# Moving the recurrence chain to earlier units in the queues of ScalarE, VectorE and GpSimd

**Trace summary.** The page is one execution under the profiler, slowest core; times in us unless marked ns, Lnnn a source line. Parts: engine busy times, 40 slices in busy tenths (PEclk is TensorE's granted clock), DMA queues, the critical chain, the costliest instruction groups (busy, mean ns, idle before and its releaser), DMA issues.

```text
span 2065.9 us, 34148 instructions
## 1 busy us (share of the span) xinstructions
PE 1958.5 (95%) x11697; PEld 1855.7 (90%) x11697; DVE 1569.2 (76%) x2251; ACT 1072.6 (52%) x2053; POOL 404.9 (20%) x370
## 2 busy tenths in 40 slices
PE   6789999999997899999999999999999899999997
PEld 6778788788786689999999899999999899999997
DVE  6757868678689798778887977777777877777776
ACT  5555454654644555555555545444445544444443
POOL 2526637546476100100000001000000100000000
PEclk9989999999999999999999999999999999999999
DMA  6767686686774697767877887657767765555553
GB/s 185 204 192 227 195 260 203 197 265 199 218 234 134 186 335 248 238 203 246 268 247 223 287 273 211 193 173 234 230 183 242 248 201 175 178 174 175 177 176 125
DMA packets 368591, 442.17 MB, mean 214 GB/s; under 512 B 24640, under 2 KB 298592, under 8 KB 368448
## 3 DMA queue, kind: packets, MB, share of 16 engines
q1 hardware_dynamic: 366560, 434.64, 68.2%
q0 software_dynamic: 1888, 5.67, 0.8%
HBM read 346.00 MB, written 94.32 MB: 213 GB/s over the span
## 4 chain that ended last, share of the span: by engine, by line
PE 69%; DVE 11%; issue 7%; POOL 6%; ACT 3%; DMA 2%; SPq 0%; POOLq 0%; DVEq 0%; ACTq 0%
PE results L2112 20%; PE tail L2112 15%; PE scores_a L2112 15%; PE aux L2112 9%; PE results L1893 8%; DVE w_lo L1397 2%; DVE xc L1456 1%; DVE hn_lo L1544 1%; POOL prob L949 1%; PE aux L2016 1%; ACT w_hi L987 1%; POOL xrow L920 1%; POOL xrow L922 1%; POOL xrow L918 1%; DMA hacc<-h_scratch 1%
## 5 line engine op out<-in xcount | busy, mean ns | idle before, releaser
L1069 ACT ACTIVATE w_hi<-w_raw 128x512 fp32r<-128x512 f32 (+1 forms) x424 | 299.3, 729 | 335.8 <-PE results L2112 161.7
L1554 DVE TENSOR_TENSOR w_lo<-w_raw,w_hi 128x512 fp32r<-128x512 f32 (+1 forms) x424 | 341.8, 825 | 24.7 <-ACT w_hi L1069 24.5
L1893 PE MATMUL results<-xg_hi,w_hi 128*128 128x448 f32 (+1 forms) x560 | 211.5, 378 | 28.5 <-DVE w_lo L1397 21.9
L1893 PE MATMUL results<-xg_hi,w_lo 128*128 128x448 f32 (+1 forms) x560 | 201.1, 359 | 0.0
L1893 PE MATMUL results<-xg_lo,w_hi 128*128 128x448 f32 (+1 forms) x560 | 201.0, 359 | 0.0
L987 ACT ACTIVATE w_hi<-raw 128x1024 fp32r<-128x1024 f32 x110 | 116.5, 1059 | 162.2 <-PE results L1893 159.9
L1397 DVE TENSOR_TENSOR w_lo<-raw,w_hi 128x1024 fp32r<-128x1024 f32 x110 | 158.1, 1437 | 50.9 <-ACT w_hi L987 50.9
L2112 PE MATMUL results<-hn_hi,w_hi 128*128 128x348 f32 x576 | 187.1, 325 | 7.1 <-ACT held L1304 1.9
L2112 PE MATMUL results<-hn_hi,w_lo 128*128 128x348 f32 x576 | 185.1, 321 | 0.0
L2112 PE MATMUL results<-hn_lo,w_hi 128*128 128x348 f32 x576 | 185.1, 321 | 0.0
L2112 PE MATMUL scores_a<-hn_hi,w_hi 128*128 128x348 f32 x480 | 155.2, 323 | 0.5 <-DVE hn_lo L1544 0.4
(11 more groups left out here) (292 smaller groups left out, 5589.5 us busy)
## 6 DMA issues: line engine op xcount, KB each, us to landing
w_raw<-s_raw SPq DMA_DIRECT2D x120, 512.0 KB, 4.0
w_raw<-in_w_up SPq DMA_DIRECT2D x144, 256.0 KB, 4.1
w_raw<-in_w_down SPq DMA_DIRECT2D x144, 256.0 KB, 3.6
w_lo<-s_scratch SPq DMA_DIRECT2D x72, 512.0 KB, 4.2
w_hi<-s_scratch SPq DMA_DIRECT2D x144, 256.0 KB, 3.5
raw<-in_w_in SPq DMA_DIRECT2D x70, 512.0 KB, 5.0
s_raw<-xrow SPq DMA_DIRECT2D x46, 512.0 KB, 5.5
s_scratch<-w_lo SPq DMA_DIRECT2D x36, 512.0 KB, 5.3
```

The costliest lines, as they stand in the source:

```text
L1069: nc.scalar.activation(ring(w2_hi, u, ks[0], len(ks)), raw_slots(u, ks[0], len(ks)), ACT.Copy)\
L1554: nc.vector.tensor_tensor(w2_lo[u.s][:, PHYS[ks[0]]:PHYS[ks[0]] + len(ks), :], raw_slots(u, ks[0], len(ks)), ring(w2_hi.bitcast(F32), u, k ...
L1893: last = nc.tensor.matmul(out, wt, x(kx), start=(start and i == 0 and part == 0), stop=(stop and i == len(ks) - 1 and part == 2))
```

**Timings so far.**

- median of the runs: 2066.34 us
- the profiled execution: time, span: 2067.69 us, 2065.9 us
- TensorE busy, VectorE, ScalarE, GpSimd: 95%, 76%, 52%, 20% of the span
- granted TensorE clock, mean: 0.987 of full speed
- one mid block, 407.20 to 550.90 us: 143.70 us; TensorE 134.97, VectorE 105.78, ScalarE 79.33, GpSimd 81.24 busy
- the last block with the way into the MLP: about 551 to 744 us

**Computes.**

```python
xc = conv_b + sum(conv_w[j] * upad[:, j:j + t] for j in range(CONV_WIDTH))
...
r = jax.nn.sigmoid(jnp.einsum('bthi,hij->bthj', xh, wa).reshape(b, t, LRU_WIDTH) + ba)
i = jax.nn.sigmoid(jnp.einsum('bthi,hij->bthj', xh, wx).reshape(b, t, LRU_WIDTH) + bx)
log_a = -RG_C * r.astype(jnp.float32) * jax.nn.softplus(-lam.astype(jnp.float32))
a = jnp.exp(log_a)
bt = jnp.sqrt(-jnp.expm1(2.0 * log_a)) * (i * xc).astype(jnp.float32)
bt = bt.at[:, 0].add(a[:, 0] * h_prev.astype(jnp.float32))
_, h = lax.associative_scan(_lin_combine, (a, bt), axis=1)
...
lru_out = jax.nn.gelu(gt, approximate=True) * lru_h
h = x + jnp.concatenate([attn_out, lru_out], axis=-1) @ w_out
```

**Patch.** The places of the chain become named tuples. Exponential and tanh of a half stand together, behind the unit of the half's last gate; the Newton step moves from units 6 and 7 (counted without the lag) to 4 and 5, the square root from 8 to 6, the drive from 8 and 9 to 6 and 7, the scan from 9 and 10 to 8 and 9, the gelu from 9 to 8 (with a wait for the last take of its tile), and the mixing from 10 and 11 to 9 and 10. The last low part stays at units 12 and 13 where the lag is 1, and moves to 11 and 12 in mid blocks. In mid blocks GpSimd does one sum step behind its second product that stood before it.

```diff
-            "mid": {"start": (-2, -1, 0, 1), "ix0": (2, 3, 4), "ix1": (5,), "scan": (6, 7, 8), 0: (9,), 2: (10,), 3: (11,),
+            "mid": {"start": (-2, -1, 0, 1), "ix0": (2, 3), "ix1": (4, 5), "scan": (6, 7, 8), 0: (9,), 2: (10,), 3: (11,),
...
+EXPS, NEWTON, DRIVE, SCAN, MIXED, LOWS = (2, 4), (4, 5), (6, 7), (8, 9), (9, 10), (11, 12)
...
-                    if u - blk.lag in (5, 6):
-                        h = u - blk.lag - 5
+                    if u - blk.lag in EXPS:
+                        h = EXPS.index(u - blk.lag)
                         act.wait_ge(sig_done, blk.before(8) + 4 * h + 4)
...
-                    if u - blk.lag in (6, 7):
-                        h = u - blk.lag - 6
                         act.wait_ge(act_chain, chain.base + chain.n)
                         for j in (2 * h, 2 * h + 1):
                             nc.scalar.activation(tiles(rt, n)[:, j, :], tiles(rt, n)[:, j, :], ACT.Tanh,
...
-                    if u - blk.lag == 8:
+                    if u - blk.lag == NEWTON[1] + 1:
...
-                    if u - blk.lag == 9:
+                    if u - blk.lag == 8:
+                        act.wait_ge(freed, 2 + blk.before(USES) + 2 * LT)
                         nc.scalar.activation(flat(gT, n), flat(gT, n), ACT.Gelu_apprx_tanh).then_inc(gelu_done, 1)
...
-                    if u - blk.lag in (10, 11):
-                        h = u - blk.lag - 10
+                    if u - blk.lag in MIXED:
+                        h = MIXED.index(u - blk.lag)
                         act.wait_ge(mixed, blk.before(2) + h + 1)
...
-                    if u - blk.lag in (6, 7):
-                        h = u - blk.lag - 6
+                    if u - blk.lag in NEWTON:
+                        h = NEWTON.index(u - blk.lag)
...
-                    if u - blk.lag in (8, 9):
-                        h = u - blk.lag - 8
+                    if u - blk.lag in DRIVE:
+                        h = DRIVE.index(u - blk.lag)
...
-                    if u - blk.lag in (9, 10):
-                        h = u - blk.lag - 9
+                    if u - blk.lag in SCAN:
+                        h = SCAN.index(u - blk.lag)
...
-                    if u - blk.lag in (10, 11):
-                        h = u - blk.lag - 10
+                    if u - blk.lag in MIXED:
+                        h = MIXED.index(u - blk.lag)
...
-                    if u in (12, 13):
-                        h = u - 12
+                    if u - blk.lag in LOWS:
+                        h = LOWS.index(u - blk.lag)
```

**Effect.** The kernel needs nearly the same time, 0.21% more.

The changed kernel takes 2070.22 us, the median of 12 runs (2067.6 to 2073.62), against 2066.56 us before, of 12 runs too; the ratio is 1.0021, with a 95% interval of 1.0012 to 1.0029. It is slower, by some 3.7 us, where 14 us less were forecast. The profiled execution took 2070.24 us, with a span of 2068.4 us, 2.5 us more than that of before.

A forecast was written before the change was run, and what follows sets the result against it. TensorE should set the pace, but VectorE's queue was taken to hold the second half of each mid block's units; -18 (three mid blocks) - 2 (first) + 6 (last) = -14 us, giving 2052 us, range 2042 to 2064.

The forecast's parts named there:

- some 7 us are lost there: Mid blocks, end of unit 4 to end of unit 13: nine units need 43.8 us plus some 3, but take 53.8.
- 6 of the 7 us come back in each mid block: Mid blocks: the Newton step moves into VectorE's idle time and the rest is spread, giving 18 us in three blocks.
- GpSimd's second product holds VectorE a little at unit 5: Mid blocks: after the change this and the still long scans keep the gain at 6 of the 7 us.
- two more table loads per block cost nothing: Exponential and tanh at units 2 and 4 split the sigmoids; ScalarE's two more table loads fall in its idle time.
- the first block gives 2 us: First block: smaller tiles and a crowd similar to the mid blocks', so 2 us were forecast as gain.
- the last block loses 6 us: Last block: VectorE waits in the Newton step at unit 5 for GpSimd's first product; splits and a load of sums slip.
- The strongest way to the other side: Last block's wait costs some 16 us, mid blocks give 3 us each: 2073 us; slower by over 0.3% had chance 0.06.

**Why the prediction was wrong.**

Forecast were 2052 us, 14 us less than before, with 2042 to 2064 us as the range; the change made the kernel 3.7 us slower (2066.56 to 2070.22). A time within 0.3% of the one before had been given a chance of 0.18.

**The main cause.** The mid blocks, which should have paid for the change, gained 2 us in the trace instead of 18. What made the change slower and not faster is that the chain's last piece on ScalarE, the copy of the mixed half, moved with the chain to unit 9 and came to stand in front of the high split for unit 12. The copy waits for VectorE (9.91 us of idle time on ScalarE), the split waits behind it, and TensorE waits 2.75 us before unit 12 and then, in the third mid block, runs at the lower of its clock's two levels (0.51 granted over 3.4 us). Before, VectorE's scan made it wait 2.48 us at the same place, with the same slower clock: one holder went, another took its place. With the copy alone moved back behind the split, and nothing else, the kernel took 2061.16 us, 9.1 us less and inside the range. The rest of the 16 us that the mid blocks lack is not the copy's: the forecast for them was too high without it as well, as the second step below shows.

**The second cause.** The last block, for which a loss of 6 us was forecast, became 6.9 us longer, as VectorE waited 9.20 us in the Newton step for GpSimd. With its chain alone at its old place the kernel took 2065.0 us, 5.2 us less. With that and the mixing of the mid blocks (product, copy and low part) put back it took 2055.64 us.

Step by step:

- *That the second half of a mid block's units is held by VectorE's queue, and that some 7 us are lost there.* The loss was right in size. It was read as many late takes and splits; but in the third mid block one wait of 2.48 us and the slower clock behind it (the first ten steps from matmul to matmul took 3.69 us, where they take 2.17 us at the upper level) made up some 4 of the 7 us, and four waits of 0.17 to 0.99 us another 2.5. A loss with one holder is not given back in proportion to the work moved.
- *That 6 of the 7 us come back in each mid block.* This is the step that failed. VectorE's queue was followed piece by piece, ScalarE's only for its table loads. The trace before showed ScalarE waiting 11.30 us at this copy, with the split for unit 12 done ahead of it; one unit sooner, that wait falls on the split. The prediction put that wait at nothing. The size was wrong besides: even with the whole mixing put back the three mid blocks gave 9.7 us (430.0 to 420.3), a little over 3 each and half of the forecast. With the copy alone moved, TensorE still waited 3.5 us in these units of the third mid block: 1.06 us before the last gate products and 0.75, 0.22, 0.42 and 1.04 us before units 8, 10, 11 and 12. No run takes these waits apart.
- *That GpSimd's second product holds VectorE a little at unit 5.* It does, more than was thought: VectorE's first Newton operation of the second half took 2.54 us there while GpSimd ran its product, as against 0.63 us in the first half, and the take of unit 6 began 3.2 us after TensorE had made that unit's result (465.54 to 468.69). TensorE waited 0.20 us before unit 8 and no longer. With GpSimd's product alone made sooner, TensorE's wait before unit 12 stayed at 2.55 us and the kernel took 2068.04 us.
- *That two more table loads per block cost nothing, as ScalarE is idle.* Right as far as the trace tells: the stretch from the first take to that of unit 4 in the third mid block is 25.5 us with them (428.1 to 453.6) and was 25.8 us.
- *That the first block gives 2 us.* It gave 3.3 us, but this was a guess that came out: no wait was named for it, and no run alters the first block alone.
- *That the last block loses 6 us, since VectorE would wait in the Newton step for GpSimd's square sums.* Right: VectorE waited there for 9.20 us. The block lost 6.9 us in the trace, 2 to 6 us in three others with the same last block, and putting its chain back gave 5.2 us.
- *The strongest way to the other side*, the last block losing 16 us while GpSimd's loads hold the mid blocks to 3 each, had the right two places, but not ScalarE's copy. The outcome came from the mid blocks, which gave less than 1 us each on average, and not from a larger loss in the last block.

In the profiled executions the MLP, which the change doesn't touch, takes 2.1 us more (1337.7 and 1339.9). Of this 1.6 us lie at one place, near 1642 us: TensorE waits 2.2 us there in both, and only in the changed kernel does the clock fall. In the five kernels of the experiments it falls there too (0.93 granted between 1625 and 1650 us, as in the changed kernel; 1.00 before the change). Whether that comes from the changed moment of the wait or from chance stays open; one trace of the kernel before is too few.

**What to carry to other kernels.**

When a chain that crosses several engines is moved forward in their queues, follow each engine's queue and ask at each wait that moves what now stands behind it. A piece that waits for another engine may move past idle time for nothing, but in front of a split, a copy or a load that TensorE needs soon it hands its wait on; each engine's piece of the chain can be placed by itself, the consumer's later than the producer's. And where a stage loses time in one large wait, name what releases that wait and what would release it next, before the work elsewhere in the stage is counted as gain.

**What the runs showed of the hardware.**

A wait of TensorE of 2.48 to 2.75 us could cost some 1.6 times its length. After it the granted clock was 0.51 to 0.57 over the next 3.4 to 4 us in the traces of before and of the change (ten steps from matmul to matmul took 3.69 us in place of 2.17, as measured where the clock stayed up (209.27 to 211.44 us, changed kernel); some 1.5 us lost), while after a wait of 1.04 us, in the trace with the copy moved, it stayed at 1.00. It is not certain: in the first mid block of the changed kernel's trace a wait of 2.73 us had no lower clock behind it (1.00 over the next 3.8 us), and that block was 2.5 us shorter than before, where the second was 1.0 us longer and the third 0.5 us shorter.

ScalarE did not pass a waiting instruction: the split at 492.44 came right after the copy at 491.58, and with the copy put later it ran at 485.71, when unit 10 was done. The Trainium skill, "TensorE: Matmul & The Clock Gate", section "Architectural detail", says that ACT and DVE, which are ScalarE and VectorE, are strict FIFO: each takes its instructions in order. For ScalarE this trace agrees.

VectorE and GpSimd held one another up. Timelines of the changed kernel, VectorE and GpSimd at unit 5:

```profile
461.59 1.42 DVE L1397 TENSOR_TENSOR w_lo<-raw,w_hi 128x1024 fp32r<-128x1024 f32 x1 [0.47 <-ACT w_hi L988]
462.94 2.54 DVE L1583 TENSOR_SCALAR av<-av 128x896 f32<-128x896 f32 x1
...
461.89 3.11 POOL L939 TENSOR_TENSOR ix<-ix,xc 128x896 f32<-128x896 f32 x1
```

The same VectorE operation (`av<-av`) took 0.63 us in the half before, and GpSimd's product 2.13 us there. GpSimd's product starts while VectorE's low split runs (461.59 to 463.01); from that split's end to its own at 465.00 are 2.0 us, about what it takes alone. VectorE's next operation, which starts at 462.94, ends at 465.48, 0.5 us behind the product. The Trainium skill, "SBUF — State Buffer", section "SBUF: two separate sides", says that VectorE and GpSimd share a port pair under an exclusive lock: a GpSimd operation, or a VectorE operation in a two-port mode or with two inputs in SBUF, holds it for the whole instruction if it starts first, and the other blocks. These rows agree with that; in which mode VectorE's operation ran they do not show.
